# Plain up chunks and down tiles multiplied in two token halves of 256 columns

**Trace summary.** One profiled execution on the slowest core, in us unless ns is written; L12 is line 12 of the kernel. 1 busy time (PEld: TensorE's weight loads), 2 busy tenths in 40 slices (PEclk: granted clock), 3 DMA queues, 4 the chain that ended last, 5 costly groups with the idle time before them and its releaser, 6 DMA issues.

```text
span 1657.3 us, 25270 instructions
## 1 busy us (share of the span) xinstructions
PE 1601.3 (97%) x9346; PEld 1315.3 (79%) x9346; DVE 877.2 (53%) x1584; ACT 770.6 (46%) x1280; POOL 845.6 (51%) x622
## 2 busy tenths in 40 slices
PE   7999999999999989999999999999999999999999
PEld 6876678787667778777998899888877798889987
DVE  7427574402756267666764056624666676216640
ACT  4445552634555264556553155433555655225531
POOL 3542316433330524526874498535353786369843
PEclk9999999999999979999999999999999999999999
DMA  7322103222210312212222332233221222222232
GB/s 276 108 78 72 59 29 141 87 103 77 73 58 26 116 40 96 77 52 102 102 94 71 114 116 101 83 121 109 78 78 52 77 102 94 100 98 102 101 105 86
DMA packets 27171, 151.26 MB, mean 91 GB/s; under 512 B 3920, under 2 KB 4176, under 8 KB 13200
## 3 DMA queue, kind: packets, MB, share of 16 engines
q1 hardware_dynamic: 23968, 142.78, 25.0%
q10 hardware_dynamic: 3120, 7.36, 1.2%
HBM read 143.18 MB, written 2.10 MB: 88 GB/s over the span
## 4 chain that ended last, share of the span: by engine, by line
PE 59%; issue 24%; POOL 13%; DVE 2%; ACT 1%; DMA 1%; POOLq 0%; ACTq 0%; SPq 0%; DVEq 0%
PE ring L662 35%; PE scores L662 13%; POOL w_lo L642 12%; PE outs L662 5%; PE outs L734 1%; PE scores L714 1%; DMA xt<-in_x 1%; PE ring L714 1%; PE ring L743 1%; PE scores L743 1%; PE ring L757 1%; POOL w_lo L598 1%; ACT w_hi L1252 1%; POOL w_fold L631 0%; DVE xt L1987 0%
## 5 line engine op out<-in xcount | busy, mean ns | idle before, releaser
L642 POOL TENSOR_TENSOR w_lo<-w_stage,w_hi 128x258 fp32r<-128x258 f32 (+5 forms) x460 | 580.8, 1294 | 767.4 <-ACT w_hi L1252 564.1
L662 PE MATMUL ring<-xh,w_lo 128*128 128x512 f32 x976 | 390.5, 400 | 25.2 <-DVE w_lo L1747 10.8
L662 PE MATMUL ring<-xh,w_hi 128*128 128x512 f32 x976 | 385.2, 395 | 0.0
L662 PE MATMUL ring<-xl,w_hi 128*128 128x512 f32 x976 | 384.1, 394 | 0.0
L662 PEld LDWEIGHTS ring<-xh,w_lo 128*128 128x128 f32 x976 | 184.5, 189 | 77.1 <-issue 18.4
L662 PEld LDWEIGHTS ring<-xh,w_hi 128*128 128x128 f32 x976 | 184.6, 189 | 40.0
L662 PEld LDWEIGHTS ring<-xl,w_hi 128*128 128x128 f32 x976 | 184.8, 189 | 38.2 <-issue 0.5
L1632 ACT ACTIVATE w_hi<-w_stage 128x1408 fp32r<-128x1408 f32 (+1 forms) x54 | 86.4, 1599 | 160.9 <-PE ring L662 83.1
L1252 ACT ACTIVATE w_hi<-w_stage 128x2064 fp32r<-128x2064 f32 (+2 forms) x83 | 123.8, 1506 | 74.8 <-PE ring L662 64.8
L598 POOL TENSOR_TENSOR w_lo<-w_stage,w_hi 128x2048 fp32r<-128x2048 f32 x18 | 84.5, 4694 | 16.1 <-ACT w_hi L1639 16.1
L2172 DVE TENSOR_TENSOR xt<-xt,ring 128x512 f32<-128x512 f32 x32 | 22.0, 688 | 129.2 <-PE ring L662 129.2
(11 more groups left out here) (372 smaller groups left out, 3561.5 us busy)
## 6 DMA issues: line engine op xcount, KB each, us to landing
w_stage<-in_mixed SPq DMA_DIRECT2D x62, 1032.0 KB, 4.8
w_stage<-in_up SPq DMA_DIRECT2D x44, 1024.0 KB, 4.8
w_stage<-in_down SPq DMA_DIRECT2D x32, 704.0 KB, 4.0
xt<-in_x ACTq DMA_DIRECT2D x4, 512.0 KB, 11.4
g<-q SPq DMA_DIRECT2D x16, 128.0 KB, 2.3
out_t<-xt ACTq DMA_DIRECT2D x8, 256.0 KB, 2.0
mem_f<-in_mem SPq DMA_DIRECT2D x1, 1024.0 KB, 9.6
bias_r<-in_relb SPq DMA_DIRECT2D x1, 1024.0 KB, 17.4
```

The costliest lines, as they stand in the source:

```text
L642: ins = nc.gpsimd.tensor_tensor(w_lo[:, slot, cols], source[:, cols], w_hi[:, slot, cols].bitcast(F32), ALU.subtract)
L662: ins = nc.tensor.matmul(o, lhs, rhs, start=start, stop=stop, skip_group_check=True)
```

**Timings so far.**

- median of 3 runs: 1661.86 us (1659.59 to 1665.31)
- profiled execution, its own time: 1659.13 us
- profiled execution, span: 1657.3 us
- TensorE matmul busy: 1601.3 us (97%), 9346 instructions
- TensorE weight load busy: 1315.3 us (79%), 9346 instructions
- VectorE, ScalarE, GpSimd busy: 53%, 46%, 51%
- granted TensorE clock, mean: 0.99

**Computes.**

```python
h = rmsnorm(x, norm2[l])
up = dwconv_centred(h @ w_up[l], conv_w[l], conv_b[l])   # 1024 -> 2 * 2816, taps over 3 tokens
gate, val = up[..., :D_FF], up[..., D_FF:]
x = x + (jax.nn.silu(gate) * val) @ w_down[l]            # 2816 -> 1024
```

**Modification.**

`by_token_halves` runs the whole sum over k for the left 256 columns of the bank and then for the right 256 columns. Every weight block is loaded twice as often, for half the columns. The semaphore that hands over the bank is raised by the last matmul of the right half. In the down tiles the wait for an activation tile (`ready`) is asked in the left half. The first chunk of each layer (`proj` with `ready`) and the seven products stay as they were.

```diff
+            def by_token_halves(o, n, w, x, ready=None):
+
+                for first in (0, HALF_TOK):
+                    cols = slice(first, first + HALF_TOK)
+                    for k in range(n):
+                        if ready is not None and first == 0:
+                            ready(k)
+                        (w_h, w_l), (x_h, x_l) = w(k), x(k)
+                        r3(o[:, cols], w_h, w_l, x_h[:, cols], x_l[:, cols], k == 0, k == n - 1, k == n - 1 and first > 0)
...
-                    proj(("gate", l, f), c % 2, 0, i, 1)
-                    proj(("val", l, f), c % 2, 1, i, 1)
+                    for t, kind in enumerate(("gate", "val")):
+                        by_token_halves(acquire((kind, l, f), i, 1), KD, lambda k, t=t: (wtile(w_hi, c % 2, k, t), wtile(w_lo, c % 2, k, t)),
+                                        lambda k: (xh[:, k, :], xl[:, k, :]))
...
-                            for k in range(nf):
+
+                            def act_ready(k, s=s):
                                 if s == 0 and k >= nf - 2:
                                     pe.wait_ge(S("act_split"), FT * l + f0 + k + 1)
-                                w = slice(k * P, k * P + P)
-                                r3(o[:, :], w_hi[:, (c + s) % 2, w], w_lo[:, (c + s) % 2, w], act_h[:, k, :], act_l[:, k, :],
-                                   k == 0, k == nf - 1, k == nf - 1)
+
+                            def weights(k, slot=(c + s) % 2):
+                                return w_hi[:, slot, k * P:k * P + P], w_lo[:, slot, k * P:k * P + P]
+
+                            by_token_halves(o, nf, weights, lambda k: (act_h[:, k, :], act_l[:, k, :]), act_ready)
```

**Forecast.** The prediction took TensorE to set the end from the up projection on, its matmuls following without a gap. It summed 1661.9 - 5 (pace) + 11.6 (four stands) = 1668.5 us and predicted 1668 us, range 1661 to 1674.

**Outcome.** Run time went up by 1.2%.

| | before | after |
|---|---|---|
| median | 1660.72 us (1658.56 to 1665.31, 4 runs) | 1681.55 us (1676.85 to 1684.12, 4 runs) |
| ratio, 95% interval | | 1.0117 [1.0099, 1.0134] |
| span of the profiled execution | 1657.3 us | 1678.8 us |
| TensorE matmul busy | 1601.3 us, 9346 | 1612.7 us, 11554 |
| TensorE weight load busy | 1315.3 us (79%) | 1417.5 us (84%) |

The change made the kernel 1.2% slower. The rows of after follow that answer to those of before; first the chain of waits around the end of the second pass of the first layer (start us, us, what, matmuls).

The account below looks back on a forecast made before the run.

Parts of the forecast that it names:

- four stands of 2.9 us: First down tile at each pass end: TensorE waits about 2.9 us for the last activation tile, four times, 11.6 us lost.
- The way out that it named: Other three pass ends: other work shortens the activation chain, only the pass shown waits 2.9 us, pace gain holds; 1659.8 us.
- Two halves then cost 226.6 ns: Plain chunks and down tiles: two 256-column matmuls at 113.3 ns each cost 2.4 ns less than one of 512 columns.
- 5 us gained: Plain chunks and down tiles of two layers: 2,208 matmuls, each 2.4 ns cheaper as two halves, about 5 us gained.

**Why the prediction was wrong.**

**The main cause.** TensorE stands still at each of the four pass ends, because the first down tile, in two halves, asks for the last activation tile after 3.4 us instead of 6.9, while the chain on VectorE and ScalarE that makes this tile still takes about 6 us. With that earlier wait alone, and all matmuls whole, the kernel took 1682.76 us against 1660.96, and its down stages 18.7 us more; the change itself took 1681.55 against 1660.72. With the change kept, but the first of four down tiles whole again, so that the wait falls where it was, it took 1657.39 against 1662.39. And with all down tiles left in halves, but the waiting blocks moved so far back that no stand remained, the down stages took 244.0 us in sum instead of 264.4, against 241.5 before.

**The stand was foreseen, and its size was right.** The prediction worked out four stands of 2.9 us, 11.6 us, from the timeline of one pass end. The profile has four, 10.5 us: 3.0 in the second passes and 2.2 in the first ones. The way out that it named (only one pass end waits, 1659.8 us) did not come about.

**The step that failed: a stand was priced as its length alone.** "TensorE stands for about 2.9 us ... 11.6 us lost" leaves out what TensorE does afterwards. Behind three of the four stands the granted clock went to 0.50 for about 3.4 us, where half matmuls follow each other by 213 ns; up to 16 of them at 213.3 instead of 117.8 ns are about 1.5 us each time, 4.6 us in all. With whole matmuls and the same wait the clock fell behind all four. The Trainium skill, in "TensorE: Matmul & The Clock Gate", section "HAM oscillation — how this bites in real kernels", tells of a kernel whose TensorE fell back to the low clock in each wait of about 3 to 5 us for a transfer. This trace agrees at three of four stands, and here stands of 2.2 to 3.0 us were enough.

**The second step that failed: one pace for all half matmuls.** "Two halves then cost 226.6 ns" took the 113.3 ns of the products inside the loops for every place, and counted 5 us gained. Inside the loops it held: a plain chunk took 10.88 us instead of 10.99. But the same shape also ran at 117.8 ns, and nearly all down tiles did: 15.55 us for two instead of 15.11. Of the 2,112 half matmuls of the down tiles some 2,000 were 117.8 - 114.5 = 3.3 ns slower than half a whole one, so 6.6 us were lost where 5 had been counted as a gain over all parts. The kernel before shows both paces for the first 24 matmuls of the seven products, in the first turn of a first-pass loop and in the next:

```profile
796.08 2.83 PE scores L662 x24
...
816.82 2.72 PE scores L662 x24
```

That is 117.9 ns each, then 113.3. The prediction had read a later turn only.

**The sum.** The four down stages grew by 22.9 us, from 241.5 to 264.4: 10.5 of waiting, 4.6 of low clock, 6.6 of pace, and about 1 in all for the first matmuls behind the stands. The plain chunks came out even: with them alone in halves the kernel took 1661.52 us, ratio 1.0003 [0.9993, 1.0014]. The forecast had +11.6 and -5, so 6.6 in all. Of what it missed, some 11.6 us are pace (5 counted as a gain, 6.6 lost) and some 5.6 us the low clock and the first matmuls behind the stands; the stands themselves were 1.1 us shorter than forecast. Only part of the pace is there without the stands: with them gone, the down stages in halves lost 2.5 us, all of it in the first passes.

**What the pace depends on is only half known.** It is no property of the code: with the waiting blocks moved to the end of the first tile, so that no stand remained at the pass ends, the same down tiles ran at 117.8 ns in the first passes (62.19 us a stage) and at 113.3 ns in the second (59.84 and 59.73 us). In the kernel after, the second-pass tiles began at 113.3 ns and went on at 117.8 ns from the stand on, so a stand can bring the slower pace. With the down tiles alone in halves all four stages did so, the one included behind whose stand the granted clock stayed at 1.00, so the low clock is not needed for it. In the first passes of the kernel after the down tiles had the slower pace from their start, before their stand; a wait of 0.7 us for GpSimd comes just before the plain chunk ahead of them. With the first tile whole the first-pass stages ran at 113.3 ns too (60.00 us), so a whole tile led back from it there. But with the earlier wait and all matmuls whole, the half products of the next loop were at 117.8 ns at first, so whole matmuls don't always lead back. What selects the pace inside the chip is open.

**What to carry to other kernels.**

When a sum is cut into pieces that run one after the other, each input is asked for earlier by the share of the pieces that come later: check the slack of every wait inside the loop (here 0.6 us) before counting the pace. A stand of 2 to 3 us on TensorE cost more than its length here; behind it the clock and the pace are to be read as well, and an experiment that makes the stand alone prices it at once. Where only one tile holds the tight wait, leave that tile whole: here that turned 1.2% slower into 0.23% faster.

**What the runs showed of the hardware that was not expected.**

- A matmul of 128x128 weights with 256 moving columns at a granted clock of 1.00 has two steady paces, 113.3 and 117.8 ns from start to start, and keeps one for tens of microseconds. 512 columns took 228.9 ns, and 233.3 ns behind a stand (26.60 us for 114). The slower pace costs 4.5 ns a matmul at 256 columns and 4.4 ns at 512, so twice as many matmuls lose twice as much by it. At a granted clock of 0.50 it was 213.3 ns for 256 columns and about 427 for 512. The Trainium skill, in "TensorE: Matmul & The Clock Gate", section "Back-to-back issue gap", gives N / 1.2 ns for N columns at the low clock, counted without the weight loads; 213.3 and 426.7 ns are the estimates by it, and the trace agrees. For the high clock it gives N / 2.4 + 2.5 ns in the same way, an estimate of 109.2 ns for 256 columns; the trace, with a weight load to each matmul, shows 113.3 at best.
- A stand of 2.2 us was followed by the low clock behind one pass end (897 us) and not behind another (1434 us) in the same execution.
